# A hybrid attention and gated-recurrence layer on eight cores: the gate projection moved ahead of the key-value product, and VectorE's backward step reordered

**Profiler page.** How to read it: one execution, slowest core, us unless ns; L and a number is a source line. 1 busy time by engine, 2 the same in 40 slices (tenths; PEclk the granted TensorE clock), 3 DMA queues, 4 the chain that set the end, 5 groups by cost and what they waited for, 6 DMA issues and landing times.

```text
span 620.0 us, 11842 instructions; the slowest of 8 cores (613.2 to 620.0 us)
## 1 busy us (share of the span) xinstructions
PE 501.6 (81%) x3488; PEld 239.4 (39%) x3488; DVE 442.9 (71%) x821; ACT 399.6 (64%) x662; POOL 147.2 (24%) x143
## 2 busy tenths in 40 slices
PE   0699959998998787899999984577788998887890
PEld 0244524544544433344444442233333334333330
DVE  1144547886888746687888885467878988989674
ACT  2254346665767746678887876458858878885542
POOL 5020300010000110012111121020113546547576
PEclk9999988998999979999999998668889999999996
DMA  8999963095135560000000006300040221231324
GB/s 131 175 193 170 211 129 119 2 189 127 62 119 126 99 110 2 1 2 2 2 1 2 1 2 147 57 2 2 1 137 1 103 103 70 101 104 69 126 113 170
DMA packets 16382, 50.81 MB, mean 82 GB/s; under 512 B 1824, under 2 KB 7392, under 8 KB 14784
## 3 DMA queue, kind: packets, MB, share of 16 engines
q0 software_dynamic: 7824, 19.14, 19.5%
q1 hardware_dynamic: 8496, 30.91, 15.3%
HBM read 56.86 MB, written 8.39 MB: 105 GB/s over the span
## 4 chain that ended last, share of the span: by engine, by line
PE 42%; ACT 18%; DVE 14%; issue 13%; DMA 9%; POOL 2%; DVEq 1%; ACTq 1%; POOLq 0%; SPq 0%
PE pr L243 17%; PE ps L243 11%; DMA stg<-tab 5%; PE pv L482 5%; DMA xt<-xG 3%; ACT x L637 3%; ACT x L635 3%; ACT sig L639 2%; DVE y L917 2%; ACT px L601 2%; ACT x L641 2%; DVE ke L944 2%; PE pv L322 2%; PE pv L472 1%; DVE p L846 1%
## 5 line engine op out<-in xcount | busy, mean ns | idle before, releaser
L243 PE MATMUL ps<-xt,w 128*128 128x512 bf16 x576 | 149.7, 407 | 0.0
L243 PE MATMUL pr<-xt,w 128*128 128x512 bf16 x384 | 94.0, 391 | 0.0
L243 PEld LDWEIGHTS ps<-xt,w 128*128 128x128 bf16 x576 | 57.2, 103 | 64.9 <-issue 17.1
L1181 POOL TENSOR_TENSOR s<-yr,cm 128x384 bf16<-128x384 f32 x32 | 26.4, 826 | 196.5 <-DVE yr L991 196.5
L635 ACT ACTIVATE x<-ps,der 128x512 f32<-128x512 f32 x40 | 27.5, 687 | 67.3 <-PE ps L243 51.7
L601 ACT ACTIVATE px<-ps 128x928 f32<-128x928 f32 (+1 forms) x48 | 46.0, 958 | 12.4 <-PE ps L297 12.3
L243 PE MATMUL pr<-w,xs 128*128 128x512 bf16 x160 | 37.2, 389 | 20.4 <-DMA w<-w_in 18.0
L243 PEld LDWEIGHTS pr<-xt,w 128*128 128x128 bf16 x384 | 35.0, 100 | 42.3 <-issue 6.4
L243 PE MATMUL pr<-w,xt 128*128 128x512 bf16 x192 | 45.8, 383 | 0.6 <-DVE vh L905 0.5
L917 DVE TENSOR_TENSOR_SCAN y<-m,x 128x512 f32<-128x512 bf16 x20 | 24.5, 1225 | 24.6 <-ACT x L641 24.6
L1175 POOL TENSOR_SCALAR s<-yc,cm 128x128 bf16<-128x128 f32 x32 | 24.4, 761 | 64.5 <-ACT cm L661 64.5
(11 more groups left out here) (127 smaller groups left out, 1007.7 us busy)
## 6 DMA issues: line engine op xcount, KB each, us to landing
stg<-tab SPq DMA_DIRECT2D x12, 896.0 KB, 5.5
lnb<-xN SPq DMA_DIRECT2D x16, 512.0 KB, 3.5
out<-lnb SPq DMA_DIRECT2D x15, 512.0 KB, 2.7
w<-w_in POOLq DMA_DIRECT2D x5, 1024.0 KB, 11.3
xt<-xG POOLq DMA_DIRECT2D x4, 1024.0 KB, 29.7
w<-w_in POOLq DMA_DIRECT2D x3, 768.0 KB, 57.7
xt<-xE POOLq DMA_DIRECT2D x4, 512.0 KB, 8.7
w<-w_out POOLq DMA_DIRECT2D x2, 1024.0 KB, 12.8
```

What stands on the lines that cost most here:

```text
L243: ins = e.matmul(out, lhsT=lhs(k), rhs=rhs(k), start=(k == 0), stop=(k == 7))
L1181: e.tensor_tensor(out=S16[n % 2][:, m1 * 128:m1 * 128 + 384].rearrange("p (m c) -> p m c", m=3), in0=YR[:, :, :], in1=CM[n % 2][:, m1:m1 + ...
```

**Timings so far.**

- time, median of 3 runs: 622.66 us (621.34 to 624.02)
- time of the profiled execution: 621.57 us
- its span on the slowest core (613.2 to 620.0 us over the cores): 620.0 us
- TensorE matmul busy: 501.6 us, 81%
- VectorE busy: 442.9 us, 71%
- ScalarE busy: 399.6 us, 64%
- GpSimd busy: 147.2 us, 24%
- granted TensorE clock, 380 to 400 us: 0.60
- granted TensorE clock, 400 to 420, 420 to 440, 440 to 460 us: 0.74, 0.91, 0.83
- granted TensorE clock, 460 to 600 us: 1.00

**Reference program.**

```python
h = jnp.einsum('btd,de->bte', x, w_in) + b_in
q_a, k_a, v_a, g_a, q_h, z_fwd, z_bwd, i_h, g_h = jnp.split(h, split_at, axis=-1)
o_a = neighbourhood_attention(heads_a(q_a), heads_a(k_a), heads_a(v_a), rpb) * jax.nn.silu(g_a)

def hgrn2_forget(z, lb_logits, layer):      # per head and channel
    lb = jnp.cumsum(jax.nn.softmax(lb_logits, axis=0), axis=0)[layer]
    f = lb + (1.0 - lb) * jax.nn.sigmoid(z)
    return jnp.log(f), 1.0 - f              # log decay, key

def step(S, inp):                            # one chunk of 64 tokens
    qc, kc, vc, gc = inp
    b = jnp.cumsum(gc, axis=2); b_last = b[:, :, -1:, :]
    o_inter = jnp.einsum('bhtd,bhde->bhte', qc * jnp.exp(b), S)
    a = jnp.einsum('bhtd,bhtsd,bhsd->bhts', qc, jnp.exp(diff), kc)   # causal
    o_intra = jnp.einsum('bhts,bhse->bhte', a, vc)
    S = jnp.exp(b_last)... * S + jnp.einsum('bhsd,bhse->bhde', kc * jnp.exp(b_last - b), vc)
    return S, o_inter + o_intra

o_h = o_fwd + o_bwd                          # one scan per direction
o_h = o_h * lax.rsqrt(jnp.mean(jnp.square(o_h), axis=-1, keepdims=True) + RMS_EPS) * hg_norm_gain
o_h = o_h * jax.nn.silu(g_h)
y = jnp.einsum('bte,ed->btd', jnp.concatenate([o_a, o_h], axis=-1), w_out) + b_out
out = layer_norm(DEEPNORM_ALPHA * x + y)     # gain, bias
```

**Modification.** Z ahead of the key-value product, and the backward order of VectorE.

On TensorE, z of unit n+3 is done inside iteration n, ahead of `kvmat(n)` (and so ahead of `ssmat` and `ytile`), where it was the first thing of iteration n+1; the prologue is written out. On VectorE, in the backward pass, the order after `scan` was key product, query product, log sum, state chain, gate product, and is now state chain, key product, log sum, query product, gate product. No operation is added or removed.

```diff
-            for n in range(-2, 20):
+            zblk(0)
+            vblk(0)
+            vblk(1)
+            zblk(1)
+            vblk(2)
+            vblk(3)
+            zblk(2)
+            for n in range(0, 20):
                 z, o = n + 2, n - 1
-                zblk(z)
-                if n >= 0:
-                    tmat(n)
-                    vblk(4 + n)
-                else:
-                    vblk(2 * n + 4)
-                    vblk(2 * n + 5)
+                tmat(n)
+                vblk(4 + n)
                 if o >= 0 and unit(o)[3]:
                     omat(o)
                 if z < 20 and unit(z)[3]:
                     qhblk(z)
-                if n >= 0:
-                    kvmat(n)
+                zblk(n + 3)
+                kvmat(n)
 
             for n in range(20, 41):
-                z, o, k = n + 2, n - 1, n - 29
+                o, k = n - 1, n - 29
                 bo = 20 <= o < 40 and unit(o)[3]
-                if z < 40:
-                    zblk(z)
                 if n < 40:
                     tmat(n)
                 if o < 40 and unit(o)[3]:
                     omat(o)
                 if bo:
                     ghblk(o)
+                if n + 3 < 40:
+                    zblk(n + 3)
                 if n < 40:
                     kvmat(n)
                 if bo:
@@ VectorE, backward loop @@
                     aggregate(k)
                 if z < 40:
                     scan(z)
+                if n < 40:
+                    state(n)
                 if u < 40:
                     kprod(u)
-                    qprod(u)
                 if bo:
                     addlog(o)
-                if n < 40:
-                    state(n)
+                if u < 40:
+                    qprod(u)
                 if bo:
                     ogated(o)
```

**After the run.** Run time went up by 6.6%.

The changed kernel takes 663.21 us (662.93 to 664.43, 4 runs) against 622.03 us for the kernel before: a ratio of 1.066, interval 1.063 to 1.069. It is 41 us slower, where 12 us less was forecast. From here on the ratio of each kernel is to the kernel before, run beside it on the same chip; that kernel took 622.0, 621.2 and 619.8 us in the three sets of runs, so ratios compare better than times across sets.

A forecast was written before the change was run, and what follows sets the result against it. Rings of waits were taken as the bound, with VectorE next in units with a tile; 6.6 us there, 6 halo, 1.5 middle and 0 forward gave 14 us less, shaded to 12: 610.5 us, range 604 to 619.

The forecast's parts named there:

- Units with a tile: Backward units with output tiles: VectorE becomes the bound, its 0.69 us idle caps the gain; 0.6 x 11 = 6.6 us less.
- ScalarE's wait for z: Backward units with output tiles: ScalarE's 1.66 us idle per unit until z is there goes with z one slot earlier.
- Halo units: About four backward units where nothing overlaps: with z ahead they overlap, about 1.5 x 4 = 6 us less.
- the ring of z, key-value product, states and key product: Backward halo units: z 3.62 us plus an estimated 3.5 us of small steps, about 7.1 us against 7.7 us.
- Middle units: Five backward units between halo and output tiles: 0.3 us less each, 1.5 us.
- Forward pass: Only z and the key-value product swap places; state chain input comes 1.8 us later: 0, give or take 2 us.
- The strongest way to slower that the prediction named: Longer key-value ring at the lower clock: forward and five middle units 0.4 us each slower, 631 us; slower 0.05.

**Why the prediction was wrong.**

The main cause of the measured outcome, 622 to 663 us, is contention between VectorE and GpSimd, brought on by VectorE's new order. It shows in the units with a tile, those in which TensorE also computes one output tile. In the changed kernel the log sum and the query product, each with two SBUF operands, start beside GpSimd's two layer-norm products (2.4 to 2.8 us each) and do not end before them: 2.83 us instead of 0.69 and 0.75 us. With those GpSimd products cut to 16 of 1024 columns (no gain and bias on the others) the changed kernel takes 621.0 us, 42 us less, while the kernel before is only 7 us shorter for the same cut (614.1 us). So about 35 of the 41 us hang on the products being there at full length. With VectorE's new order alone the kernel takes 645.8 us, with TensorE's half alone (z, the gate pre-activation, ahead of the key-value product) 620.4 us.

Point by point:

- **Units with a tile: wrong in sign, and the failed step.** The prediction named VectorE as the bound, with 0.69 us idle in a unit of 11.66 us, and took a gain of 0.6 us a unit, 6.6 us. With that it took for granted that VectorE's operations last as long in the new order as in the old. They did not: log sum and query product together lasted up to 4.22 us longer in a unit because of what GpSimd did beside them. The first eight of these units took 122.3 us instead of 95.0, 27.3 us more, and the remainder of the kernel another 5.0 us. The removal of ScalarE's wait for z, which the prediction also named, did happen. The trace of the kernel before had the warning: the output product, also 128x512 with two SBUF operands, took 736 to 2311 ns, and 0.98 us where it touched the end of a GpSimd product.
- **Even TensorE's half gained nothing in these units**, 11.6 us against 11.7 us, as the output product moved next to GpSimd's bias product and took 1.73 us. With the GpSimd products cut, the same half ran at 10.5 to 10.8 us a unit. The prediction was right that VectorE would be the next bound (it waits for no other engine in those 11.6 us), but took its blocked time for nil.
- **Halo units, where only the state is computed: forecast 6 us less, measured 0.6 us more.** A step that failed too: the ring of z, key-value product, states and key product (estimated at 7.1 us) was not the one that closed. ScalarE's first activation writes a buffer that the key product of two units earlier must have read, and the new order puts the state chain ahead of the key product: 3.1 us of activations, the scan, the state chain and the key product, 7.60 us. With VectorE's old order these units took 6.0 us and gave 9.6 us.
- **Middle units, with an output but no tile: forecast 1.5 us less, measured 8.2 us more.** The prediction left out that z ahead of the key-value product also stands ahead of the mean-square product, from which log sum, state chain and GpSimd's scaled states follow. With TensorE's half alone, a unit went from 9.2 us to 10.5 to 10.9 us, and the first to 13.3 us; with z behind the mean-square product they were back at 8.9 to 9.3 us, the first at 10.5 us, and that kernel took 611.7 us, ratio 0.987.
- **Forward pass: right.** Forecast 0, give or take 2 us; measured +0.6 us.
- **The strongest way to slower that the prediction named**, a longer ring at the clock's lower level, 631 us, bears on the forward and middle units, and kept the units with a tile as they were. It missed the main cause. The granted clock did fall, from 1.00 to 0.86 between 465 and 545 us, but TensorE was waiting for VectorE there, and with the GpSimd products cut it was 1.00 there again. The traces leave it little room as a cause: six units with a tile (487.3 to 583.4 us, against 476.8 to 547.0 before) took 25.9 us longer, VectorE's busy time grew by 25.7 us (88.1 against 62.4), and VectorE's waits for TensorE were 4.1 us against 3.9.

On the contention the Trainium skill, in "SBUF — State Buffer", section "Who interferes with whom", says that a VectorE instruction with two SBUF inputs contends with a GpSimd instruction that reads SBUF, and that the second to issue is blocked until the first is done. This case's trace agrees: the log sum that started 0.51 us into GpSimd's gain product ended 0.55 us after it, and the residual, with one of its operands in PSUM, took 1.21 us beside the same GpSimd product in the trace of the kernel before. The section's remark that issue order decides who is blocked is seen too: where the key product came first, GpSimd's product took 2.79 instead of 2.36 us.

How the rest adds up: the two halves alone give ratios of 0.9986 and 1.0414, the whole change 1.066. The surplus over the two, about 16 us, was not split by a run of its own. By the starts of the activations it lies in two places. About 10 us are the halo gain of TensorE's half, which is lost under VectorE's new order. Another 9 to 10 us lie in the first eight units with a tile, where the whole change costs 27.3 us, VectorE's half alone 19.6 us and TensorE's half alone 1.8 us less than before; with z late, the log sum is blocked in fewer units (1492 ns in the mean against 1764), which is part of it. The other stretches take about 3 us back.

**What to carry to other kernels.**

Before an order is changed on VectorE, mark each of its operations by how many operands it reads from SBUF, and lay GpSimd's long operations beside them: a sum of old durations holds only if the neighbours stay the same (0.69 us became 2.83 us here). In this kernel the operations with an operand in PSUM (0.69 to 1.22 us), and the statistics with their one operand (0.68 us each), took the same beside GpSimd's long products as without them: those are the ones to put there. And when a matmul block is moved ahead, list everything that stands behind it on TensorE, not only the next block: here TensorE's half gained nothing (620.4 us) with z ahead of both the key-value and the mean-square product, and 8 us (611.7 against 619.8) once the mean-square product was left in front of z, both with VectorE's old order.

**What the runs showed of the hardware that was not expected.**

- A VectorE `scalar_tensor_tensor` with two SBUF operands of 128x512 took 0.69 to 0.75 us alone and 2.83 us when started 0.3 to 0.5 us behind a GpSimd operation of 2.6 to 2.8 us; its span in the profile counts as busy, so a blocked VectorE looks busy (479.5 us against 442.9 for the same instructions).
- It works in both directions: GpSimd's 128x128 scaling took 0.60 us where VectorE was elsewhere and 1.56 us beside the key product and log sum in the middle units of the changed kernel; cut to 16 columns, its layer-norm products took 0.22 us with VectorE's old order and 0.36 to 0.38 us in the changed kernel.
